# Hybrid GLA, convolution and mixture-of-experts step: the output projection's second pass by group, and modulation rows broadcast from DRAM

### What does this kernel compute?

```python
mod = (cond @ w_mod + b_mod)[:, None, :]                 # one row of 2048 per group and per part
sh1, sc1, g1, sh2, sc2, g2 = jnp.split(mod, 6, axis=-1)
m = mixer(x * (1 + sc1) + sh1)                           # ends in  concat(y_gla, y_conv) @ w_out
x = layernorm(ALPHA * x + g1 * m, ln1_g, ln1_b)          # LN1
h = x * (1 + sc2) + sh2
logits = h @ w_router + b_router                         # 16 experts
# softmax, best expert group, top 2 in it; then for each expert, over its tokens:
#   (silu(h @ w_g[e]) * (h @ w_u[e])) @ w_d[e], weighted and added;  w_g, w_u: 2048x1024, w_d: 1024x2048
x = layernorm(ALPHA * x + g2 * f, ln2_g, ln2_b)
```

### What does the change do?

There are four edits. The second pass of the output projection runs over its 8 units once for g = 0 and then again for g = 1, with the transposes of group 0 inside the second round and its logits behind it; the slots are given back only in the second round. DVE takes and normalizes group 0 as soon as its half is done (`half_out`). The rows are first written to a DRAM scratch (`keep`, two DMAs of 8 KB for each place), and read back broadcast, one DMA of 1 MB per group and place. POOL's work on `xres` waits for `tab_rdy` 2, the last write of the step table. At the start, the constants' load moves behind six small loads, and the Silu ahead of the tap rows, the inputs and the rest.

```diff
-H2T_BANKS = (0, 1, 2, 7)
+H2T_BANKS = (0, 1, 2, 5)
+        scratch = nc.dram_tensor("rows_scratch", (3, G, D), F32).ap()
...
 (POOL)      pool.wait_ge(s_lnb, 32)
+            pool.wait_ge(tab_rdy, 2)
...
 (ACT)
-            act.dma_start(const[:, :], table).then_inc(s_const, 16)
             act.dma_start(rows[0:16, :], r128(c_ctx)).then_inc(s_rows, 16)
...
             act.dma_start(rows[56:88, :], r128(b_mod[0, 0:2 * D])).then_inc(s_rows, 16)
+            act.dma_start(const[:, :], table).then_inc(s_const, 16)
+            act.wait_ge(s_rows, 96)
+            nc.scalar.activation(rows[0:32, :], rows[0:32, :], ACT.Silu).then_inc(silu_c, 1)
             act.dma_start(taprow[0:TAPS, :], w_dw[0]).then_inc(s_tap, 16)
...
-            act.wait_ge(s_rows, 96)
-            nc.scalar.activation(rows[0:32, :], rows[0:32, :], ACT.Silu).then_inc(silu_c, 1)
...
             segment_out(3)
+            def keep(place, signal):
+                for g in range(G):
+                    act.dma_start(scratch[place, g].rearrange("(q j) -> q j", q=NQ),
+                                  modrow[g:97 + g:32, place, :]).then_inc(signal, 16)
+            def broadcast(dst, place, signal):
+                for g in range(G):
+                    act.dma_start(dst[:, g, :], scratch[place, g].partition_broadcast(P)).then_inc(signal, 16)
+            act.wait_ge(seg_add, 1)
+            keep(0, g1_row)
...
-            act.wait_ge(seg_add, 1)
+            act.wait_ge(g1_row, 32)
             broadcast(g1b, 0, g1_in)
             act.wait_ge(row2, 1)
+            keep(1, mod2_row)
+            keep(2, mod2_row)
             act.wait_ge(state_out, 16)
+            act.wait_ge(mod2_row, 64)
             broadcast(G2b, 2, mod2_in)
             broadcast(B2b, 1, mod2_in)
...
 (PE)        wide_pass([0, 1, 2, 3])
-            wide_pass([4, 5, 6, 7])
+            for g in range(G):
+                for u in range(PASS_UNITS):
+                    at = (n + u) % SLOTS
+                    pe.wait_ge(slot[at], 16 * ((n + u) // SLOTS + 1))
+                    for i in range(2):
+                        kt = 2 * u + i
+                        for hf in range(2):
+                            last = mm(ps[4 + 2 * g + hf][:, :], hT[:, kt, g * P:(g + 1) * P],
+                                      ring[:, at, i * 1024 + hf * BANK:i * 1024 + (hf + 1) * BANK],
+                                      start=(kt == 0), stop=(kt == KT - 1))
+                    if g == 0 and u == PASS_UNITS - 1:
+                        last.then_inc(half_out, 1)
+                    if g == 1:
+                        last.then_inc(used, 1)
+                    if g == 1 and u == 4:
+                        h2_transposed(0)
+            n += PASS_UNITS
+            logits(0)
             pe.wait_ge(m_ev, 4)
             seg_units(3, range(0, 8))
+            h2_transposed(1)
+            seg_units(3, range(8, 10))
+            logits(1)
+            seg_units(3, range(10, 11))
             seg_units(3, range(11, 16))
...
 (DVE, evacuate(p, g) is the old inner loop of lines 1167 to 1176 for one pass and group)
+            evacuate(0, 0)
+            evacuate(0, 1)
             for g in range(G):
+                if g == 0:
+                    dve.wait_ge(half_out, 1)
+                else:
+                    dve.wait_ge(used, PRE_UNITS - SEG_UNITS)
+                evacuate(1, g)
+                dve.wait_ge(dch, n)
                 v.bn_aggr(small[:, 36 + 2 * g:38 + 2 * g], stats[:, g, :, :]).then_inc(ln_v, 1)
-            for g in range(G):
                 dve.wait_ge(ln_s, g + 1)
```

More of the change, by code:

```diff
@@ L858, in _, with h2_transposed @@
             wide_pass([0, 1, 2, 3])
-            wide_pass([4, 5, 6, 7])
-            pe.wait_ge(m_ev, 4)
-            seg_units(3, range(0, 8))
-            for g in range(G):
+            def h2_transposed(g):
                 pe.wait_ge(h2_rdy, g + 1)
@@ L872, in _, with logits @@
                     last.then_inc(h2T_ps, 1)
-                seg_units(3, (range(8, 10), range(10, 11))[g])
+            def logits(g):
                 if g == 0:
@@ L881, in _ @@
                 last.then_inc(lg_ps, 1)
+            for g in range(G):
[16 more added lines that the diff above has]
+            logits(0)
+            pe.wait_ge(m_ev, 4)
+            seg_units(3, range(0, 8))
+            h2_transposed(1)
+            seg_units(3, range(8, 10))
+            logits(1)
+            seg_units(3, range(10, 11))
             seg_units(3, range(11, 16))
@@ L1160, in _, with evacuate @@
             v.tensor_tensor(modrow[:, 1, :], modrow[:, 1, :], lnrow[:, 1, :], ALU.add).then_inc(row2, 1)
-            dve.wait_ge(g1_in, 128)
-            for p in range(2):
-                dve.wait_ge(used, PRE_UNITS - SEG_UNITS + (p - 1) * PASS_UNITS)
-                for g in range(G):
-                    for hf in range(2):
-                        q = 2 * p + hf
-                        cs = slice(q * BANK, (q + 1) * BANK)
-                        ins = v.tensor_tensor(g1b[:, g, cs], ps[4 * p + 2 * g + hf][:, :], g1b[:, g, cs], ALU.mult)
-                        ins.then_inc(m_ev, 1)
-                        dve.wait_ge(m_ev, 4 * p + 2 * g + hf + 1)
-                        link(v.scalar_tensor_tensor(xres[:, g, cs], xres[:, g, cs], ALPHA, g1b[:, g, cs], ALU.mult, ALU.add))
-                        v.bn_stats(stats[:, g, q, :], xres[:, g, cs]).then_inc(dch, 1)
-                        n += 1
-            dve.wait_ge(dch, n)
-            for g in range(G):
+            dve.wait_ge(g1_in, 32)
+            def evacuate(p, g):
+                nonlocal n
+                for hf in range(2):
+                    q = 2 * p + hf
+                    cs = slice(q * BANK, (q + 1) * BANK)
+                    ins = v.tensor_tensor(g1b[:, g, cs], ps[4 * p + 2 * g + hf][:, :], g1b[:, g, cs], ALU.mult)
+                    ins.then_inc(m_ev, 1)
+                    dve.wait_ge(m_ev, 4 * p + 2 * g + hf + 1)
+                    link(v.scalar_tensor_tensor(xres[:, g, cs], xres[:, g, cs], ALPHA, g1b[:, g, cs], ALU.mult, ALU.add))
+                    v.bn_stats(stats[:, g, q, :], xres[:, g, cs]).then_inc(dch, 1)
+                    n += 1
+            dve.wait_ge(used, PRE_UNITS - SEG_UNITS - PASS_UNITS)
+            evacuate(0, 0)
+            evacuate(0, 1)
+            for g in range(G):
+                if g == 0:
[4 more added lines that the diff above has]
+                dve.wait_ge(dch, n)
                 v.bn_aggr(small[:, 36 + 2 * g:38 + 2 * g], stats[:, g, :, :]).then_inc(ln_v, 1)
-            for g in range(G):
                 dve.wait_ge(ln_s, g + 1)
@@ L1183, in _ @@
                 if g == 0:
-                    dve.wait_ge(mod2_in, 256)
+                    dve.wait_ge(mod2_in, 64)
                 link(v.scalar_tensor_tensor(h2[:, g, :], xres[:, g, :], small[:, 36 + 2 * g:37 + 2 * g],
```

12 lines of the change are left out of this document (4 added, 8 removed).

### What did one profiled run look like?

One profiled execution on the slowest core, in us unless ns is written; L12 is line 12 of the kernel. 1 busy time (PEld: TensorE's weight loads), 2 busy tenths in 40 slices (PEclk: granted clock), 3 DMA queues, 4 the chain that ended last, 5 costly groups with the idle time before them and its releaser, 6 DMA issues.

```text
span 1848.6 us, 17870 instructions
## 1 busy us (share of the span) xinstructions
PE 1464.4 (79%) x6799; PEld 621.1 (34%) x6800; DVE 425.9 (23%) x820; ACT 139.4 (8%) x219; POOL 61.8 (3%) x26
## 2 busy tenths in 40 slices
PE   2889999999799653768777768986998776998762
PEld 0334343344444222233132314431543321444310
DVE  0200069611211137112021202220102210102207
ACT  0001201103200000000000000000000000000001
POOL 1000000100000006000000000000000000000002
PEclk9899999999799856779788789996998878999776
DMA  9994767668499974879999999999976999976992
GB/s 325 386 401 159 267 235 267 252 248 323 184 102 207 207 243 168 362 286 415 415 412 412 415 415 413 408 415 415 326 278 261 414 415 415 349 271 238 414 368 91
DMA packets 141169, 582.25 MB, mean 315 GB/s; under 512 B 13571, under 2 KB 15707, under 8 KB 115404
## 3 DMA queue, kind: packets, MB, share of 16 engines
q1 hardware_dynamic: 129408, 562.07, 77.9%
q10 hardware_dynamic: 11724, 19.69, 7.2%
HBM read 572.28 MB, written 3.15 MB: 311 GB/s over the span
## 4 chain that ended last, share of the span: by engine, by line
PE 52%; DMA 29%; ACTq 7%; DVE 6%; issue 2%; SPq 2%; ACT 1%; DVEq 0%; POOL 0%
PE bank L652 16%; PE bank L922 12%; DMA ring<-in_w_e_up_dram 12%; DMA ring<-in_w_e_down_dram 11%; ACTq L506 7%; PE bank L934 7%; PE bank L904 7%; DMA ring<-in_w_e_gate_dram 3%; PE bank L611 2%; PE bank L954 2%; DMA ring<-in_w_in_dram 2%; DMA work<-modrow 2%; SPq L268 2%; DMA ring<-in_w_mod_dram 1%; PE bank L981 1%
## 5 line engine op out<-in xcount | busy, mean ns | idle before, releaser
L922 PE MATMUL bank<-ring,work 128*32 128x512 f32 (+2 forms) x2048 | 407.9, 685 | 101.7 <-DMA ring<-in_w_e_up_dram 44.7
L652 PE MATMUL bank<-ring,hT 128*128 128x512 f32 x896 | 401.7, 605 | 6.8 <-DMA ring<-in_w_in_dram 3.9
L934 PE MATMUL bank<-ring,work 128*32 128x512 f32 (+2 forms) x1024 | 227.1, 758 | 66.2 <-DMA ring<-in_w_e_down_dram 54.5
L652 PEld LDWEIGHTS bank<-ring,hT 128*128 128x128 f32 x896 | 170.2, 193 | 235.5 <-issue 231.3
L922 PEld LDWEIGHTS bank<-ring,work 128*32 128x32 f32 (+2 forms) x2048 | 114.9, 131 | 380.1 <-issue 171.0
L904 PE MATMUL bank<-work,arena 128*128 128x128 f32 x1024 | 123.6, 284 | 22.3 <-issue 10.8
L904 PEld LDWEIGHTS bank<-work,arena 128*128 128x128 f32 x1024 | 120.9, 199 | 37.6 <-issue 21.6
L934 PEld LDWEIGHTS bank<-ring,work 128*32 128x32 f32 (+2 forms) x1024 | 59.8, 144 | 213.7 <-DMA ring<-in_w_e_down_dram 114.5
L1314 DVE TENSOR_TENSOR arena<-bank,arena 128x512 f32<-128x512 f32 x128 | 79.3, 684 | 216.3 <-PE bank L954 207.8
L1072 DVE SCALAR_TENSOR_TENSOR arena<-work,tapT,arena 128x256 f32<-128x256 f32 x240 | 95.3, 476 | 0.0
L611 PE MATMUL bank<-ring,condT 128*32 128x512 f32 x512 | 72.3, 665 | 25.7 <-DMA ring<-in_w_mod_dram 25.7
(11 more groups left out here) (233 smaller groups left out, 707.6 us busy)
## 6 DMA issues: line engine op xcount, KB each, us to landing
ring<-in_w_e_gate_dram SPq DMA_DIRECT2D x128, 1024.0 KB, 13.6
ring<-in_w_e_up_dram SPq DMA_DIRECT2D x128, 1024.0 KB, 15.0
ring<-in_w_e_down_dram SPq DMA_DIRECT2D x128, 1024.0 KB, 18.1
ring<-in_w_mod_dram SPq DMA_DIRECT2D x96, 1024.0 KB, 10.2
ring<-in_w_in_dram SPq DMA_DIRECT2D x40, 1024.0 KB, 5.0
ring<-in_w_out_dram SPq DMA_DIRECT2D x16, 1024.0 KB, 17.6
work<-modrow ACTq DMA_DIRECT2D x16, 256.0 KB, 21.8
arena<-modrow ACTq DMA_DIRECT2D x8, 256.0 KB, 24.6
```

Of the source, the lines that this page charges most:

```text
L652: last = mm(ps[bank[k]][:, :], hT[:, kt, g * P:(g + 1) * P], ring[:, n % SLOTS, i * 1024 + hf * BANK:i * 1024 + (hf + 1) * BANK], start=(k ...
L922: last = mm(ps[bank][at:at + rows, :], XT[:, kt, 0:rows], ring[:, i % SLOTS, k * 1024 + hf * BANK:k * 1024 + (hf + 1) * BANK], start=(i < ...
L934: last = mm(ps[bank][at:at + rows, :], weights(i), ring[:, (16 + i) % SLOTS, q * BANK:(q + 1) * BANK], start=(i == 0), stop=(i == FT - 1))
```

### How long did it take before?

| | |
|---|---|
| runs of the kernel | 1846.32, 1854.79, 1846.32 us; median 1846.32 |
| the profiled execution | 1850.47 us; its span 1848.6 us |
| mean granted PE clock | 0.872 of 2.4 GHz |
| busy | PE 1464.4 us, DVE 425.9, ACT 139.4, POOL 61.8 |
| DMA | 582.25 MB, 315 GB/s over the span |
| output projection on PE | 514.6 to 624.7 |
| first `h2` transposes, logits of both done | 675.4, 695.8 |
| first expert's gather | 732.4 |

### What was predicted before the run?

It took PE's waits for slow row broadcasts, segment 5's units and the selection as the bound, up to the first gather; the gather moves 62.6 us earlier, 1846.3 - 62.6 = 1783.7 us, range 1770 to 1802.

### Faster or slower?

The kernel now needs 3.7% less time.

The changed kernel took 1783.97 us (median of 4 runs, 1775.33 to 1788.44), the kernel before 1850.55 us on the same chip (4 runs, 1846.32 to 1856.94). The ratio is 0.9632 with a 95% interval of 0.9581 to 0.9683. The predicted time was 1784, its range 1770 to 1802. The profiled execution of the changed kernel took 1788.44 us, its span is 1786.6 us and the mean granted clock 0.878.

What follows compares the result with a forecast made beforehand.

Steps and rivals of the forecast that it cites:

- steps 1 and 2: Output projection, second pass: group 0's half ends at 597.2, its `h2` comes at 607.0, hidden with 7.4 us to spare.
- step 3: Row broadcasts through DRAM: the last of six lands at 545 to 575, against a need at 602.
- step 4: Group 0's transposes take 2.0 us (above it 3.67); with three units and logits of 4.0, PE reaches 630.7.
- steps 5 to 7: Segment 5: `h2` of group 1 at 636.5; units and 2 MB of `lng`, `lnb` loading, last unit ended by 663.0.
- The rival of 206 GB/s: Segment 5's loads run at 206 GB/s, so 9 MB take 46 and not 24 us: 1805 in all; chance 0.09.
- step 8: Expert selection takes about 6 us instead of 26, ends at 655, hidden by 8; POOL's delay worth about 13.
- The sum: Whole kernel: the gather comes 62.6 us earlier, 1850.5 - 62.6 = 1787.9, or 1783.7 on the median's scale.
- step 9: Ranks, step table and way to the first gather: 2.4 + 1.5 + 2.9 after 663.0, gather at 669.8.
- step 10: POOL's 28 us of work run into the first expert step; cost taken as 0, above it 18 us.
- step 11: Kernel start: the earlier Silu gains 0, the eighth `w_mod` unit still landing at 45; otherwise 3.2 or 8.6 us.
- The broadcasts stay slow: Row broadcasts from DRAM again take 160 us, putting the gather at 735 to 736, 1850 in all; chance 0.03.
- The terms named around the sum: Whole time: `lng`, `lnb` not in the way -5.4; half clock +1.7, +0.9; first landings +4.2; POOL's clearing +0.7; 1776 to 1793.

Runs made afterwards that it cites:

- b2: The changed kernel without POOL's wait for the step table: 1799.52 us, ratio 0.9750 to the kernel before.
- c1: The changed kernel with both LN1 row loads (`lng`, `lnb`) issued later, by POOL after the second expert step has begun: 1786.04 us, ratio 0.9675.
- a3: The kernel before with POOL's wait alone: 1820.08 us, ratio 0.9874.
- a2: The kernel before with the rows broadcast from DRAM and POOL's wait, without grouping or new start: 1788.06 us, ratio 0.9679.
- c3: The changed kernel with the load of the 31 tap rows split into 16 and 15 rows: 1779.30 us, ratio 0.9635.
- a4: The kernel before with the second pass by group alone, broadcasts still from SBUF: 1868.94 us, ratio 1.0136.
- b1: The changed kernel with the grouping of the second pass undone: 1783.81 us, ratio 0.9659 to the kernel before.
- d1: The changed kernel with one LN1 row, the 1 MB gain, loaded earlier, right behind the six broadcasts: 1778.99 us, ratio 0.9647.
- a1: The kernel before with the rows broadcast from DRAM alone: 1810.67 us, ratio 0.9814.
- d2: The changed kernel with tap rows loaded as 16 and 15 and the LN1 gain loaded earlier: 1777.96 us, ratio 0.9612.

### Why was the prediction right?

Times of the prediction are compared 3.9 us earlier, since the pass began so much earlier.

- **Group 0's LN1 hidden (steps 1 and 2).** Half done at 597.2 - 3.9 = 593.3, measured 593.37; `h2` at 603.1, measured 603.15. The slack was there: PE came at 610.33 and did not wait.
- **The rows (step 3).** Landed by 535, where I had 545 to 575. Not only the estimate at half the packets was too careful but also the one at all of them: it took the rate from `lng` and `lnb`, 2 MB in 9.2 us, and the stretch runs at 371 GB/s. Nothing depended on it.
- **Transposes (step 4)** took 1.91, the value chosen at full clock (2.0); logits 3.64.
- **Segment 5 (steps 5 to 7).** Start at 626.8, measured 625.95; `h2` of group 1 at 632.6, measured 632.4; last unit done at 659.1, measured 658.4. `lng` and `lnb` took 10.1 and 14.7 us to land, so they were in the way as assumed. PE waited only for the last four units, where I had it wait for every one from the ninth on; the end is the same. The rival of 206 GB/s fell at 419.
- **Selection (step 8)** took 6.0 us and ended 10 us ahead of the last unit. The step erred in what POOL's wait protects: I let POOL start inside the selection and gave the wait about 13 us (my own figures, 675 less 663.0, give 12). In b2 it starts behind the selection and the stalls fall on the step table; the wait is worth 18.5 there and 24.9 alone. The sum for the whole change does not contain this term, so the time came out right in spite of it.
- **Table to gather (step 9)**: 665.9, measured 665.07. Sum 62.6, measured 63.4.
- **POOL in the first step (step 10)**: 0, and 0 by its cause, since the copies from PSUM ran at 0.62 us beside POOL and the 13.7 us of stalls were covered. What I did not have is that the copies begin only at 674.96, when PE has done all four banks. DVE is done with the extra steps' entries at 667.7, and then 7.2 us pass; PE waits 2.30 instead of 0.78. It is not POOL's work that makes the gap longer: in c1 POOL does nothing from 634 to 755, and DVE has the same gap:

```profile
674.74 2.48 DVE L1345 COPY work<-bank 128x512 f32<-128x512 f32 x4 [7.21 <-PE bank L938]
```

The gap goes with the load of the DMA engines while it lasts: 4.43 us at a share of 0.01 (kernel before), 5.04 at 0.32 (a3), 5.29 at 0.35 (a2), 7.21 at 1.00 (c1) and 7.23 at 1.01 (changed kernel). Why DVE, whose program enters its loop over the steps here, should depend on them no trace shows.
- **The start (step 11)**: 0; "still at 45" was 44.94. That a late engine held the unit fits c3, where another split of 31 rows brought it 5.2 us earlier; the traces do not show the engines one by one.
- **The broadcasts stay slow**: refuted at 371 GB/s; a4 shows that its wait in the second round is real once the rows are late.
- **The grouping.** The sum follows group 0 through hidden steps and does not ask what the grouping is worth; b1 shows nothing that it is worth.
- **The range.** The terms named around the sum, -5.4 and +7.5 in all, give 1778.3 to 1791.2 and not 1776 to 1793.

The times along the sum's path met within 1 us each, and the gain in the two profiled executions was 62.0 us of span against 62.6. That the time then agrees to 0.3 us (1783.7 in the sum, 1783.97 measured) is luck: 3.9 of clock against 5.3 of small losses, beside runs that spread over 13 us. The sum also stood on a median of 1846.32 for the kernel before, which one more run moved to 1850.55; from that one the medians are 66.6 apart and not 62.6.

### What carries over to other kernels?

Two waits that stand one behind the other each give their own share (36.8 and 24.9 alone, 60.6 together), and reordering around them gives nothing once they are gone; with them still there it can lose, since it puts the wait in front of the work that covered it. Ask of an elementwise engine's background work not how long it takes but what short instructions of the other engine run in its 28 us. And where the DMA engines are full, look for bytes that could move to a stretch where they idle: in d1 one megabyte moved brought the gather 2.7 us earlier, without touching any compute, though the whole time did not separate it from noise.

### What did the runs show of the hardware?

- POOL and DVE hold each other up in both directions. POOL's addition at line 345 took 25.64 us at 297.77; DVE's next 60 instructions of the convolution ran through until 322.3, and POOL ended at 323.4. In the kernel before the same addition began at 301.74, also at the change between two such runs of DVE, and took 1.56, while two short instructions of DVE took 1.69 and not 0.73. In a3 it took 50.07, two runs long; at 430.03, with no convolution beside it, 1.26. Which engine gets in first changes between executions. It costs nothing here. The Trainium skill (SBUF — State Buffer, "Who interferes with whom") states both directions, and that a reduction and an instruction with at most one SBUF input, outside the two-port modes, do not take part. The rows of a1 and the copies at 674.96 agree.
- A load of 31 rows that is 124 KB of 13 MB decided when the eighth of eight units of 1 MB landed: split into 16 and 15 rows, it came 5.2 us earlier.
- The granted clock differed between executions of the same instructions behind the same waits (13.97 or 16.73 us for 32 of them), worth 3.9 us at the start of the output projection and up to 3.3 us behind it in c1 and d2; single profiled executions of two kernels are compared only by stretches of equal clock.
- DVE's gap ahead of the first expert's copies was 4.43 us with idle DMA engines and 7.2 with full ones, and cost PE 1.5 us.
